# Two transformer blocks on one core: a finer opening, and the last layer's keys, values, queries and memory scores in another order

## The edit

In the opening, the column sums of the squares are formed in 32-row strips, copied and summed once; the constants' table no longer carries the first rotating part, which is loaded later; the modulation is cut into four groups of four blocks, each computed from its own 2 MB quarter, turned and followed by two blocks of the first walk; the first projection weights are issued ahead of all four quarters. The side work behind each tile of the first projection is spread differently. In the last layer, keys and values are taken in one walk over the features in which the values stay two features behind, and three fillers go; the normalized input for `in_b` is split half ahead of and half behind the root; `in_b` begins with the memory queries, and the scores, exponentials and normalization of three memory groups, with the rotations of keys and of the first queries, stand inside it; the attention then begins at group 3.

```diff
@@ -363,7 +364,9 @@
             def free(self, pe, n, past=None):
-                if n == 0 and past is None and self.before is not None:
+                if self.one_by_one and n < self.banks:
+                    pe.wait_ge(self.before[0].sem, self.before[1] - self.banks + n + 1)
+                elif n == 0 and past is None and self.before is not None:
                     pe.wait_ge(self.before[0].sem, self.before[1])
                 if past is not None:
...
+        strips_copied = sig("strips_copied")
         strip_sums = tmp[:, 1, LAT:T]
+        class Spread(Norm):
+            def take(self):
+                super().take()
+                self.added, self.copied = sums_done.take(), strips_copied.take()
+            def pe_strips(self, pe):
+                for k in range(0, self.nk, 2):
+                    pe.wait_ge(sq_act.sem, self.sa + k // 2 + 1)
+                    pe.wait_ge(sq_dve.sem, self.sd + k // 2 + 1)
+                    for n in (k, k + 1):
+                        j = n % 4
+                        last = pe.matmul(bank[7][32 * j:32 * j + 32, :], ones[:, 0:32], self.sq(n), start=n < 4, stop=n >= 4)
+                last.then_inc(sums_done.sem, 1)
+            def act_strips(self, act):
+                act.wait_ge(sums_done.sem, self.added + 1)
+                nc.scalar.activation(tmp[:, 1, :], bank[7][:, :], ACT.Copy, scale=1.0 / 32).then_inc(strips_copied.sem, 1)
+            def pe_sums(self, pe):
+                pe.wait_ge(strips_copied.sem, self.copied + 1)
+                pe.matmul(BSUM[:, :], ones, tmp[:, 1, :], start=True, stop=True).then_inc(sums_done.sem, 1)
...
@@ -553,7 +580,7 @@
                     yield slice(z * LAT, (z + 1) * LAT), z, mod[:, self.l, 3 * self.which * KB + k, z:z + 1]
             def dve(self, dve, k0=0, k1=KB, gains=None):
-                dve.wait_ge(gains_done.sem, 2 * self.l + self.which + 2 if gains is None else gains)
+                dve.wait_ge(gains_done.sem, 2 * self.l + self.which + 4 if gains is None else gains)
                 self.norm.wait(dve)
                 for k in range(k0, k1 + 1):
...
@@ -591,7 +618,9 @@
         ada_here = [early_here] + mod_here
         def ada_lands(q):
-            at = (2 * HIDDEN, 2 * HIDDEN + QUARTER * D, 0, HIDDEN)[q]
+            if q == 3:
+                return mix[:, :, :].rearrange("p k t -> p (k t)")
+            at = (2 * HIDDEN, 0, HIDDEN)[q]
             return arena[:, at:at + QUARTER * D]
         silu_inputs = sig("silu_inputs")
@@ -616,36 +645,32 @@
                 self.layer, self.j0, self.n, self.banks = layer, j0, n, banks
                 self.groups = n // ADA_BLOCKS
                 self.base = ada_copied.take(self.groups)
-                self.used = ada_used.take(self.groups * KB)
+                self.used = ada_used.take(self.groups)
             def rows(self, g):
-                return bank[self.banks[g % len(self.banks)]][:, 0:256]
-            def pe_tile(self, pe, t):
-                g, k = divmod(t, KB)
-                q, i = divmod(t, QUARTER)
-                if t == 0:
+                return bank[self.banks[g % len(self.banks)]][:, 0:P]
+            def pe_group(self, pe, g):
+                if g == 0:
                     pe.wait_ge(silu_done.sem, 1)
-                if i == 0:
-                    pe.wait_ge(ada_here[q].sem, 16)
-                w = ada_lands(q)[:, i * D:(i + 1) * D]
...
-                for strip in range(4):
-                    ins = pe.matmul(self.rows(g)[strip * STRIP:(strip + 1) * STRIP, :], c_wide[:, k, :],
-                                    w[:, strip * 256:(strip + 1) * 256], start=k == 0, stop=k == KB - 1)
+                pe.wait_ge(ada_here[g].sem, 16)
+                w = ada_lands(g).rearrange("p (k j c) -> p k j c", k=KB, j=4)
+                for k in range(KB):
+                    for strip in range(4):
+                        ins = pe.matmul(self.rows(g)[strip * STRIP:(strip + 1) * STRIP, :], c_wide[:, k, :],
+                                        w[:, k, strip, :], start=k == 0, stop=k == KB - 1)
                 ins.then_inc(ada_used.sem, 1)
             def pe_turn(self, pe, g):
                 pe.wait_ge(ada_copied.sem, self.base + g + 1)
-                to = ada_columns(self.layer, self.j0 + g * ADA_BLOCKS, ADA_BLOCKS).rearrange("p (j b z) -> p b j z", j=4, b=2)
-                for b in range(2):
-                    ins = pe.matmul(to[:, b], ada_row[:, (self.base + g) % 2, b * P:(b + 1) * P], pick, start=True, stop=True)
-                ins.then_inc(ada_turned.sem, 1)
+                to = ada_columns(self.layer, self.j0 + g * ADA_BLOCKS, ADA_BLOCKS).rearrange("p (j z) -> p j z", j=4)
+                pe.matmul(to, ada_row[:, (self.base + g) % 2, 0:P], pick, start=True, stop=True).then_inc(ada_turned.sem, 1)
             def act_copy(self, act, g):
-                act.wait_ge(ada_used.sem, self.used + (g + 1) * KB)
+                act.wait_ge(ada_used.sem, self.used + g + 1)
                 if self.base + g >= 2:
                     act.wait_ge(ada_turned.sem, self.base + g - 1)
-                nc.scalar.activation(ada_row[:, (self.base + g) % 2, :], self.rows(g), ACT.Copy).then_inc(ada_copied.sem, 1)
+                nc.scalar.activation(ada_row[:, (self.base + g) % 2, 0:P], self.rows(g), ACT.Copy).then_inc(ada_copied.sem, 1)
             def turned(self):
...
@@ -787,38 +812,41 @@
             units = UNITS * (2 if even_blocks[n][3][0] is gv else 1)
             return t, even_tiles.done(t, units - 1 if last else b), units - b if last else 1, last
-        def pe_first_blocks(pe, k0, k1):
+        def pe_first_blocks(pe, k0, k1, tiles=range(FIRST)):
             if k0 == 0:
-                for n in range(FIRST):
+                for n in tiles:
                     even_tiles.wait(pe, n)
                     even_lin.free(pe, n)
-            last = split_products(pe, [even_lin.bank(n)[:, :] for n in range(FIRST)], [even_tiles.parts(n) for n in range(FIRST)],
+            last = split_products(pe, [even_lin.bank(n)[:, :] for n in tiles], [even_tiles.parts(n) for n in tiles],
                                   split_x(T), KB, lambda k: n1.ready(pe, k), range(k0, k1))
             if k1 == KB:
                 for ins in last:
                     ins.then_inc(block_done.sem, UNITS)
-        def pe_ada(pe, q):
-            for t in range(q * QUARTER, (q + 1) * QUARTER):
-                ada_a.pe_tile(pe, t)
         def pe_begin(pe):
-            pe.wait_ge(loaded.sem, 16 * SMALL)
+            pe.wait_ge(constants_here.sem, 16)
+            n1.norm.pe_strips(pe)
             n1.norm.pe_sums(pe)
-            pe_ada(pe, 0)
-            pe_ada(pe, 1)
+            keep_busy(pe, 3, 6)
+            ada_a.pe_group(pe, 0)
             ada_a.pe_turn(pe, 0)
             keep_busy(pe, 3, 6)
             pe_first_blocks(pe, 0, 1)
-            pe_ada(pe, 2)
-            pe_first_blocks(pe, 1, 2)
-            pe_ada(pe, 3)
+            ada_a.pe_group(pe, 1)
+            pe_first_blocks(pe, 1, 2, range(1))
+            ada_a.pe_turn(pe, 1)
+            pe_first_blocks(pe, 1, 2, range(1, FIRST))
+            ada_a.pe_group(pe, 2)
             pe_first_blocks(pe, 2, 3)
-            ada_a.pe_turn(pe, 1)
+            ada_a.pe_turn(pe, 2)
             pe_first_blocks(pe, 3, 4)
+            ada_a.pe_group(pe, 3)
+            pe_first_blocks(pe, 4, 5, range(1))
+            ada_a.pe_turn(pe, 3)
+            pe_first_blocks(pe, 4, 5, range(1, FIRST))
         def pe_even_in(pe):
-            pe_first_blocks(pe, KB // 2, KB)
+            pe_first_blocks(pe, 5, KB)
             for n, (t, c0, m, (dst, i)) in enumerate(even_blocks):
                 if n < FIRST:
...
@@ -875,9 +903,11 @@
         even_end = even_tiles.first + even_tiles.n
+        FROM = AHEAD + 1
         def early_behind(t):
-            first = lambda t: 1 + 3 * (t - AHEAD) // 2 if t >= AHEAD else 0
+            first = lambda t: (3 * (t - FROM) + 1) // 2 + (t >= 11) + (t >= 15) if t >= FROM else 0
             return range(first(t), first(t + 1))
...
                 for k in range(KB):
                     act.wait_ge(B["post"].sem, self.base + k + 1)
                     x.act(act, k)
                     x.norm.act_square(act, k, x.norm.src(k))
-                    if k == 4:
-                        self.proj.split_held(act, split_hi)
...
@@ -2716,19 +2748,23 @@
                     if x is not None and k >= 2:
                         x.dve(dve, k - 2)
                         x.dve(dve, k - 1)
+                    if k == held:
+                        self.proj.split_held(dve, split_lo)
                 if x is not None:
                     x.dve(dve, KB - 2)
                     x.dve(dve, KB - 1)
-                    self.proj.split_held(dve, split_lo)
+                    if held == KB:
+                        self.proj.split_held(dve, split_lo)
         class Blocks:
```

(173 more changed lines are left out.)

22 lines of the change are left out of this document (13 added, 9 removed).

## The program it belongs to

```python
def rms_norm(x, w):
    xf = x.astype(F32)
    y = xf * lax.rsqrt(jnp.mean(xf * xf, axis=-1, keepdims=True) + EPS)
    return (y * w.astype(F32)).astype(x.dtype)
...
    for layer in range(DEPTH):
        ml = [m[:, None, :] for m in jnp.split(jax.nn.silu(c) @ ada_w[layer] + ada_b[layer], N_MOD, axis=-1)]
        mc = jnp.split(jax.nn.silu(c_ctx) @ ada_w[layer] + ada_b[layer], N_MOD, axis=-1)
        a_lat = modulate(rms_norm(h_lat, norm1_w[layer]), ml[0], ml[1])
        a_ctx = modulate(rms_norm(h_ctx, norm1_w[layer]), mc[0], mc[1])
        if layer % 2 == 0:
            o_lat, o_ctx = even_mixer(a_lat, a_ctx, even_w_in[i], ...)
...
# second block, last layer (shared_k, shared_v come from rms_norm_2(h, norm_kv) @ w_kv_shared)
        mkv = mem_n @ w_mem_kv[l]
...
            proj = hn @ w_in_b[b]
            q = proj[..., :SWA_Q_HEADS * HEAD_DIM].reshape(bsz, seq, SWA_Q_HEADS, HEAD_DIM)
            mq = proj[..., SWA_Q_HEADS * HEAD_DIM:].reshape(bsz, seq, MEM_HEADS, HEAD_DIM)
            q = apply_partial_rope(q, cos, sin)
            y = sliding_window_attention_with_sinks(q, shared_k, shared_v, sinks[b])
        m_out = memory_attention(mq, mk, mv)
        mixed = jnp.concatenate([y, m_out], axis=-1) @ w_out[l]
        h = h + rms_norm_2(mixed, norm_mix_post[l])
```

## Where the time went without the edit

| what | value |
|---|---|
| three runs | 1863.0, 1867.08, 1868.79 us |
| the profiled execution's time / its span | 1865.92 / 1864.0 us |
| TensorE matmul busy | 1782.8 us (96%) |
| VectorE / ScalarE / GpSimd busy | 1204.5 / 878.2 / 144.2 us |
| chain that ended last | PE 86%, DVE 6%, ACT 4%, issue 2%, DMA 1% |
| read from HBM | 253.79 MB |
| mean granted TensorE clock | 0.985 |

### Its profile

The page is one execution under the profiler, slowest core; times in us unless marked ns, Lnnn a source line. Parts: engine busy times, 40 slices in busy tenths (PEclk is TensorE's granted clock), DMA queues, the critical chain, the costliest instruction groups (busy, mean ns, idle before and its releaser), DMA issues.

```text
span 1864.0 us, 38942 instructions
## 1 busy us (share of the span) xinstructions
PE 1782.8 (96%) x15448; PEld 1570.3 (84%) x15448; DVE 1204.5 (65%) x1947; ACT 878.2 (47%) x1463; POOL 144.2 (8%) x133
## 2 busy tenths in 40 slices
PE   6999999999999999999999999999999999899997
PEld 3784677788888878777888999999899998689997
DVE  3787864786678675434556775577676556757653
ACT  3426633542143235455444664457644463464443
POOL 0002002000000100023431000100100000010000
PEclk9999989999999999999999999999999999899999
DMA  8664013365555523210005555534365644036563
GB/s 328 226 231 144 1 47 120 112 195 173 169 168 164 163 93 128 83 51 5 4 14 163 159 180 188 185 126 147 123 200 182 177 151 139 1 102 204 183 175 104
DMA packets 71038, 256.68 MB, mean 138 GB/s; under 512 B 7552, under 2 KB 11520, under 8 KB 69760
## 3 DMA queue, kind: packets, MB, share of 16 engines
q1 hardware_dynamic: 70912, 254.87, 41.9%
HBM read 253.79 MB, written 1.05 MB: 137 GB/s over the span
## 4 chain that ended last, share of the span: by engine, by line
PE 86%; DVE 6%; ACT 4%; issue 2%; DMA 1%; SPq 0%; POOL 0%; DVEq 0%; ACTq 0%; POOLq 0%
PE bank L386 24%; PE bank L388 23%; PE bank L387 23%; PE bank L378 2%; PE bank L2085 1%; DMA arena<-ada_w 1%; ACT weights_hi L329 1%; PE bank L1071 1%; PE bank L2110 1%; DVE weights_lo L336 1%; PE bank L2090 1%; PE bank L1056 1%; PE bank L405 1%; DVE a L2383 1%; ACT arena L2275 1%
## 5 line engine op out<-in xcount | busy, mean ns | idle before, releaser
L386 PE MATMUL bank<-x_hi,weights_hi 128*128 128x256 f32 (+1 forms) x2008 | 638.5, 318 | 24.9 <-DVE x_lo L424 6.3
L388 PE MATMUL bank<-x_hi,weights_lo 128*128 128x256 f32 (+1 forms) x2008 | 628.6, 313 | 0.0
L387 PE MATMUL bank<-x_lo,weights_hi 128*128 128x256 f32 (+1 forms) x2008 | 628.5, 313 | 0.0
L336 DVE TENSOR_TENSOR weights_lo<-ring,weights_hi 128x1024 fp32r<-128x1024 f32 x374 | 458.5, 1228 | 225.6 <-ACT weights_hi L329 222.6
L329 ACT ACTIVATE weights_hi<-ring 128x1024 fp32r<-128x1024 f32 x374 | 393.0, 1055 | 406.1 <-PE bank L388 404.5
L386 PEld LDWEIGHTS bank<-x_hi,weights_hi 128*128 128x128 f32 x2008 | 385.5, 192 | 59.9 <-issue 24.3
L387 PEld LDWEIGHTS bank<-x_lo,weights_hi 128*128 128x128 f32 x2008 | 386.0, 192 | 22.7 <-issue 1.7
L388 PEld LDWEIGHTS bank<-x_hi,weights_lo 128*128 128x128 f32 x2008 | 385.5, 192 | 21.7
L388 PE MATMUL bank<-hidden_hi,weights_lo 128*128 128x256 f32 (+1 forms) x864 | 271.7, 314 | 0.0
L386 PE MATMUL bank<-hidden_hi,weights_hi 128*128 128x256 f32 (+1 forms) x864 | 271.7, 314 | 0.0
L387 PE MATMUL bank<-hidden_lo,weights_hi 128*128 128x256 f32 (+1 forms) x864 | 271.7, 314 | 0.0
(11 more groups left out here) (384 smaller groups left out, 2183.3 us busy)
## 6 DMA issues: line engine op xcount, KB each, us to landing
ring<-mlp_w SPq DMA_DIRECT2D x128, 512.0 KB, 4.2
ring<-w_ffn_in SPq DMA_DIRECT2D x88, 512.0 KB, 3.3
a<-ada_t SPq DMA_DIRECT2D x32, 512.0 KB, 3.4
mix<-ada_t SPq DMA_DIRECT2D x32, 512.0 KB, 4.1
ring<-w_ffn_out SPq DMA_DIRECT2D x32, 512.0 KB, 3.5
ring<-gdn_w_in SPq DMA_DIRECT2D x24, 512.0 KB, 3.3
ring<-even_w_in SPq DMA_DIRECT2D x18, 512.0 KB, 5.0
arena<-ada_w SPq DMA_DIRECT2D x4, 2048.0 KB, 22.6
```

Of the source, the lines that this page charges most:

```text
L336: nc.vector.tensor_tensor(w_lo[:, g % AHEAD, :], ring[:, g % RAW, :], w_hi[:, g % AHEAD, :].bitcast(F32), ALU.subtract).then_inc(lo_done[g ...
L386: pe.matmul(dst, lhs[0](k), rhs[0](k), start=start and k == 0, stop=False)
L387: pe.matmul(dst, lhs[0](k), rhs[1](k), start=False, stop=False)
L388: last = pe.matmul(dst, lhs[1](k), rhs[0](k), start=False, stop=stop and k == nk - 1)
```

## On the chip

The edit saved 1.0% of the run time.

The changed kernel takes 1848.47 us in the median of five runs (1844.91 to 1855.77), beside 1868.79 us for five runs of the kernel before (1863.0 to 1870.7). The ratio is 0.9898, 95% interval 0.9873 to 0.9923, so 19.1 us less, 14 to 24 us. The kernel before was timed again in the two sets of the experiments, with medians of 1863.52 (25 runs) and 1865.67 us (12 runs), against which 1848.47 us would be 15.0 and 17.2 us less; the changed kernel was timed in the first set only. Ratios of the experiments are those against the kernel before in the same set. The profiled execution took 1848.69 us, its span is 1846.6 us, 17.4 us less than before.

A forecast was written before the change was run, and what follows sets the result against it. The prediction took TensorE as busy for 96% of the span, with gains only where it waits or does filler work. Terms of -6.5, -4.5 and -3 us took 1867.1 us to 1853.1 us, range 1846 to 1861.

The forecast's parts named there:

- the three places: Opening, last layer's keys and values, and its queries and attention: terms of -6.5, -4.5 and -3 us.
- The opening: Start to first product: one weight quarter instead of two and shorter sums, first product at 25 to 26 us; -6.5 us.
- The loss to the lower clock: Opening: TensorE does less before its products and may start them at the lower clock; some gain comes back, no size given.
- The fillers: Last layer's keys and values: two fillers of 1.73 and 2.16 us removed, part of the -4.5 us term.
- The one walk: Last layer's keys and values: values fill part of the time keys waited for operands, part of the -4.5 us term.
- The queries and the attention: Last layer: three groups' softmax and keys' rotation leave the 14.2 us gap, scores lengthen the query walk; -3 us.
- The other side: First walk, keys' walk and queries start at lower clock without fillers: about 6 us each, 1871 us; little weight, slower 0.03.

## Afterwards

### Why the prediction came out right in its outcome, and where its steps missed

**Forecast and result.** The forecast was 14.0 us less, 1853.1 us in a range of 1846 to 1861 us. Measured were 1848.47 us, 19.1 us less than the kernel before, with an interval of 14 to 24 us. The outcome fell within the range; its terms fit less well. In the two traces the three places gave 8.4, 2.7 and 3.9 us, where 6.5, 4.5 and 3 were put: together 15.0 us of the spans' 17.4 us. That the sum came close is in part luck, as one miss of 1.9 us and one of 1.8 us go opposite ways.

**The main cause** has two parts. In the opening the first modulation group needs one 2 MB quarter of weights instead of two, and that quarter's landing sets the first product: 24.86 us instead of 31.31 us. With the second quarter issued first, all else as changed, the first product came at 31.43 us and the kernel took 1856.5 us; of these 6.6 us, 4.95 us are the group's later start and 1.6 us its half pace behind the longer wait. In the last layer the gain comes mostly from letting the query walk take each PSUM bank as VectorE frees it, instead of waiting for all four, and from moving the memory softmax off the gap ahead of the attention. With the release of single banks taken out of the changed kernel the stretch from keys to queries went from 17.90 to 23.32 us, 4.4 us of it waiting and the rest a lower granted clock, and the kernel to 1857.9 us. In the kernel before, that release and two fillers out gave 5.0 of the 6.6 us that the changed kernel gains from first key product to first mixing product.

**The opening was put at 6.5 us and gave 8.4 us.** The first product was forecast at 25 to 26 us and came at 24.86 us, by the mechanism named: one quarter instead of two. The shorter sums matter too, but less: with the whole sums put back the first product was 1.99 us late. The sums also start 2.1 us earlier (9.81 instead of 11.88 us), since the constants land without the rotating part; no run takes that back alone. The term was too small behind that point. A wait of 1.23 us at the fifth block of the first walk is gone, the 2.5 us wait for the fourth tile's low part fell to 0.9 us, and the 3.3 us at half pace that followed it did not come (the next product after that wait is 0.80 us long before and 0.50 us after). A third modulation group inside the walk, 1.95 us, and further turns cost about 2.4 us (from the first product to that wait 28.25 us before, 29.40 us after, with the 1.23 us gone). In sum -6.45 - 1.23 - 1.6 - 1.5 + 2.4, which is -8.4 us. The loss to the lower clock that the term allowed for was not there in this execution; in another one the same opening had its strips and filler run at half pace for longer and the first product came at 27.06 us.

**The fillers were the step that failed.** For keys and values, removing 1.73 and 2.16 us of filler and filling the keys' waits with values was put at -4.5 us. In the kernel before, with only these fillers out, the stretch fell by 1.72 us and a wait of 2.91 us came to light: the query walk waited until the last value bank was scaled. The query walk behind then began at a granted clock of 0.53 and gave 1.49 us back. The filler had stood in a wait that I had not looked for, and the line of the diff that removes this wait, the release bank by bank, was in no term.

**The one walk costs rather than gives.** I expected the values to fill time in which keys waited. With two walks, fillers out and banks released singly the stretch took 15.75 us; with one walk and the same release 17.90 us. In the one walk all four tiles finish at its end, and the first query tile's low part, made from 1537.44 us on, was waited for until 1538.72 us. Part of the cost may be another piece of the change: half of the queries' normalized input is now split behind the root, 1.69 us of ScalarE directly ahead of that tile's high part. Walk and split were never run apart. When all banks are waited for, the changed order is worse still, 22.34 us against 18.88 us. The term's -4.5 us against a measured -2.70 us hides a gain of about 4.5 us that I had not seen (4.4 us of waiting in the changed kernel; 3.1 us of the stretch and 1.5 us of half pace in the kernel before) and a cost of 2 to 3.5 us that I had not seen either.

**The queries and the attention were put at 3 us and gave more.** Walk and gap together changed by +3.90 and -7.78 us, -3.9 us in these two traces. Of the 3.90 us, 3.28 us of walking at a granted clock of 0.50 hold about 1.6 us. With the wait for all banks in both of two kernels, the softmax inside the walk is worth 5.6 us in walk and gap (36.72 against 42.30 us). Their whole times are not apart (1857.9 and 1856.69 us, 0.9960 and 0.9958 of the kernel before), so how much of it reaches the end is not shown. The mechanism, VectorE's chain of rotations, maxima and normalizations with TensorE waiting, was right. Its size was off on both sides: the gap fell by 7.78 us, and the scores and rotations cost the walk about 2.3 us at equal clock (3.90 less 1.6), where 3.3 us were charged for the scores, 1.1 us a group. The twelve score products of the three groups took 2.10 us, 0.70 us a group; the 1.12 us in the forecast's rows is a row of transposes.

**Two rows of the difference are not the change's.** The attention (-1.54 us) took 44.58 us in one execution of the old code and 40.68 us in another, at granted clocks of 0.87 and 0.97; with the new code it took 40.50, 43.04 and 47.37 us in three executions, at 0.98, 0.91 and 0.82. The last stretch (-1.42 us) took 227.97 us in a kernel that has the old code there, beside 229.38 us, and 229.38 us in one that has the new code; in the kernel before, 5.95 us of it had run at a clock of 0.71. A difference of 7 us between two single traces of this kernel can be the clock alone.

**The other side did not come.** The loss of 6 us at each of three places for want of fillers, 1871 us, did not happen; what the clock took at the start of the query walk was about 1.6 us, and no row had given the 6 us. The first walk and the walk of the keys ran at a granted clock of 1.00 in this trace.

### What to carry to other kernels

A filler in front of a stage is a sign to ask what the stage really waits for: take it out, look for the wait behind it, and check whether a wait for the last of several buffers could be a wait for the first. When a stage needs a share of a large load, count the bytes ahead of its first use, not the bytes in all; here 2 MB less ahead of the first group was worth 5 us of landing, and 6.6 us with the half pace behind the longer wait. Merging two walks also moves the end of every tile to the end of the walk, so count when the next tiles can be prepared, and what each engine has to do ahead of them. And compare whole times as well as stretches: a stretch that was 4.6 us shorter left two kernels with the same time.

### What the runs showed of the hardware

Waits of TensorE were followed by a stretch at or near the lower of its two clocks, 1.2 GHz: behind 2.52 us the next 3.32 us had a granted clock of 0.51, behind 2.91 us the next 3.30 us had 0.53, behind 3.04 us the next 3.28 us had 0.50, and behind 5.42 us the first modulation group lasted 3.57 instead of 1.96 us. It is not the same each time: in another execution the same wait of 3.04 us was followed by 3.33 us at 0.64 and 4.00 us at 0.87. With no wait ahead of it the query walk started at 1.00. The Trainium skill, TensorE: Matmul & The Clock Gate, in Part 1, says that the throttled state is the default and that activity releases it. These rows agree: the clock was down behind each wait and came back while TensorE worked.

In the first microseconds the granted clock and the pace of the products do not agree. This is the view by stretch of the kernel before:

```profile
11.88:17.00 5.12, 5.12 (x6) 2.15 (x7) 1.72 (x3) 1.41 (x3) 0.00 (x0) 1.00 0.97 410
17.00:21.80 4.80, 4.80 (x15) 1.94 (x17) 0.00 (x0) 0.00 (x0) 0.00 (x0) 1.00 1.05 439
```

Both stretches show 1.00, but 6 products are counted in 5.12 us and 15 in 4.80 us. Four of the 15 belong to the next group; the equal ones start 0.85 us apart in the first stretch and 0.43 us apart in the second. At the start of an execution the spacing of equal products is the surer sign.

The opening's loads ran at 424 to 444 GB/s in the changed kernel, and at 425 to 446 GB/s with the second quarter first, so time there is bytes: the first quarter landed at 18.6 us and, with 2 MB more ahead of it, at 23.6 us. The Trainium skill, DMA: Bandwidth & Descriptors, under "Where 436 GB/s comes from", puts the ceiling of the ports at 435.2 GB/s; the rows lie within 3% of it, and several lie above it, up to 446 GB/s over 4.2 us. There the measurement decides.
